# Seven half-size products in place of eight in the branch-mixing matmuls of a hybrid SSD / RG-LRU layer

## What was changed

Each product of a slab (256 columns, 2048 rows) with 384 tokens is taken as a product of 2 x 2 blocks, and Strassen's scheme in Winograd's form computes it with seven block products. The blocks are the two halves of the slab's columns by the two halves of the depth (8 of the 16 blocks of 128, `HK`), and the two halves of the tokens (192, `HT`). A block product is 8 matmuls of 192 columns into half a bank.

- The block sums on the activation side (`moving_sums`, VectorE: three into new buffers `tx`, `ty`, `th`, a fourth in place, for `xnT` on GpSimd) are made once per branch. Those on the weight side (`weight_sums`: three, `last_weight_sum`: a fourth after the first product has read its block) are made for every slab, some in place, some in `s_blk`.
- The results are put together by ScalarE (`e1`, a copy) and VectorE (`combine`, `finish`), the sigmoid is taken in place, and `mixed` lies in two places.
- The order of the 32 slabs is now a list, `UNITS`: gate_m and o_m of all columns first, the gate two slabs ahead, then gate_r and o_r. Their code is written out, not looped.
- In the RG-LRU groups the gate matmuls stand ahead of the group's last slab, and the last two gelus behind Tanh. In the last group VectorE makes sums of `xnT`, the first two units' weight sums and the scaling for `rstdB` at three places of its sequence (`between`).
- The first slab of `w_o` is asked for when the last but one unit is done. The tail rows lie in the place of `Y`, and VectorE waits for their stores ahead of its additions to the residual.

```diff
+        HK, HT = KC // 2, T // 2
+        tx = [v3(arena[:, keep.at + 1536 * (1 + i):keep.at + 1536 * (2 + i)], HK) for i in range(3)]
...
+        ty = [v3(arena[:, 3 * SLABF + 1536 * i:3 * SLABF + 1536 * (i + 1)], HK) for i in range(3)]
+        th = [v3(arena[:, RY + 1536 * i:RY + 1536 * (i + 1)], HK) for i in range(3)]
+        CT0 = 3 * SLABF + 9216
+        UT = CT0 + 3 * 768
+        c_tile = [arena[:, CT0 + 768 * i:CT0 + 768 * (i + 1)] for i in range(3)]
+        e1 = arena[:, UT + 576:UT + 768]
+        s_blk = [[v3(slot[2][:, 2048 * p + 1024 * i:2048 * p + 1024 * (i + 1)], HK) for i in range(2)] for p in range(2)]
...
-        lru_rows = slot[5][:, 1536:1664]
-        tail_rows = arena[0:27, 4 * SLABF:4 * SLABF + NCONV * 128]
+        lru_rows = arena[:, RY + NCONV * 128:RY + NCONV * 128 + 128]
+        tail_rows = arena[0:27, RY:RY + NCONV * 128]
+        UNITS = []
+        for gate, out in (("gm", "om"), ("gr", "or")):
+            UNITS += [(gate, 0), (gate, 1)]
+            for i in range(8):
+                UNITS += [(out, i)] + ([(gate, i + 2)] if i < 6 else [])
+        NU = len(UNITS)
+        PRODS = 7
...
-            with sp.Fori(0, 8) as i:
-                sp.wait_ge(proj_done, 72)
-                load_slab(0, w_in, i * SLAB + OFF_GM, mix_mm, 8 * i + 1)
-                sp.wait_ge(proj_done, 74)
-                load_slab(1, a["w_out_m"], i * SLAB, mix_mm, 8 * i + 2)
-                load_slab(0, w_in, i * SLAB + OFF_GR, mix_mm, 8 * i + 4)
-                load_slab(1, a["w_out_r"], i * SLAB, mix_mm, 8 * i + 6)
-            sp.wait_ge(mix_mm, 66)
+            for u, (kind, i) in enumerate(UNITS):
+                w, at = {"gm": (w_in, OFF_GM), "gr": (w_in, OFF_GR), "om": (a["w_out_m"], 0), "or": (a["w_out_r"], 0)}[kind]
+                if u < 2:
+                    sp.wait_ge(proj_done, 72 + 2 * u)
+                else:
+                    sp.wait_ge(prod_done, PRODS * (u - 1))
+                sp.dma_start(slab[u % 2], cols(w, at + i * SLAB)).then_inc(slab_loaded[u % 2], 16)
+            sp.wait_ge(prod_done, PRODS * (NU - 1))
             with sp.Fori(0, 4) as i:
                 load_slab(0, a["w_o"], i * 512, wo_mm, 6 * i + 1)
+                sp.wait_ge(prod_done, PRODS * NU)
                 load_slab(1, a["w_o"], i * 512 + SLAB, wo_mm, 6 * i + 3)
...
-            pool.wait_ge(mix_mm, 4 * KC + 2)
+            pool.wait_ge(tx_ready, 1)
+            pool.wait_ge(proj_done, 72 + 2)
+            pool.tensor_tensor(xnT[:, 0:HK, HT:T], xnT[:, HK:KC, HT:T], xnT[:, 0:HK, HT:T], ALU.subtract).then_inc(tx3_ready, 1)
+            pool.wait_ge(prod_done, PRODS * NU)
...
+                gelu(4)
+                gelu(5)
...
+                gelu(6)
+                gelu(7)
...
+            for u, (kind, i) in enumerate(UNITS):
+                act.wait_ge(prod_done, PRODS * u + 4)
+                if u:
+                    act.wait_ge(c_ready, u)
+                A(e1, banks[4 * (u % 2) + 1][:, 0:HT], ACT.Copy).then_inc(e1_done, 1)
+                if u and UNITS[u - 1][0] in ("gm", "gr"):
+                    g_tile = c_tile[UNITS[u - 1][1] % 2]
+                    A(g_tile, g_tile, ACT.Sigmoid).then_inc(gate_sig, 1)
...
+            def moving_sums(x, t, ready, third):
+                t1, t2, t4 = t
+                link(TT(t1, x[:, 0:HK, HT:T], x[:, 0:HK, 0:HT], ALU.subtract))
+                link(TT(t2, x[:, HK:KC, HT:T], t1, ALU.subtract))
+                op = TT(t4, x[:, HK:KC, 0:HT], t2, ALU.subtract)
+                if third:
+                    link(op)
+                    op = TT(x[:, 0:HK, HT:T], x[:, HK:KC, HT:T], x[:, 0:HK, HT:T], ALU.subtract)
+                op.then_inc(ready, 1)
...
+            def weight_sums(u):
+                a11, a12, a21, a22 = quarters(u)
+                s1, s2 = s_blk[u % 2]
+                dve.wait_ge(slab_loaded[u % 2], 256 + 16 * (u // 2 + 1))
+                TT(s1, a21, a22, ALU.add).then_inc(s_ready, 1)
+                dve.wait_ge(s_ready, 4 * u + 1)
+                TT(s2, s1, a11, ALU.subtract).then_inc(s_ready, 1)
+                TT(a21, a11, a21, ALU.subtract).then_inc(s_ready, 1)
+            def last_weight_sum(u):
+                a11, a12, a21, a22 = quarters(u)
+                dve.wait_ge(prod_done, PRODS * u + 1)
+                dve.wait_ge(s_ready, 4 * u + 3)
+                TT(a12, a12, s_blk[u % 2][1], ALU.subtract).then_inc(s_ready, 1)
...
+                dve.wait_ge(e1_done, u + 1)
+                if UNITS[u][0] == "or" and UNITS[u][1]:
+                    dve.wait_ge(mix_done, UNITS[u][1])
+                link(TT(halves(at, UT + 384), spread_mid(e1, 2), v3(banks[b][:, 0:T], 2), ALU.add))
+                link(TT(arena[:, UT + 192:UT + 384], arena[:, UT + 384:UT + 576], banks[b + 1][:, HT:T], ALU.add))
+                dve.wait_ge(prod_done, PRODS * u + 5)
+                link(TT(halves(at + 576, UT), v3(arena[:, UT + 192:UT + 576], 2), spread_mid(banks[b + 2][:, 0:HT], 2), ALU.add))
+            def finish(u):
+                kind, i = UNITS[u]
+                c, b = c_tile[tile_of(u)], 4 * (u % 2)
+                dve.wait_ge(prod_done, PRODS * u + 7)
+                TT(c[:, 192:576], arena[:, UT:UT + 384], banks[b + 3][:, 0:T], ALU.add).then_inc(c_ready, 1)
+                if kind == "om":
+                    dve.wait_ge(c_ready, u + 1)
+                    link(TT(v3(c, 2), v3(c, 2), spread_mid(rstdB, 2), ALU.mult))
+                    dve.wait_ge(gate_sig, i + 1)
+                    link(TT(mixed(2 * i, 2), v3(c, 2), v3(c_tile[i % 2], 2), ALU.mult))
+                if kind == "or":
+                    dve.wait_ge(c_ready, u + 1)
+                    dve.wait_ge(gate_sig, 8 + i + 1)
+                    link(TT(c, c, c_tile[i % 2], ALU.mult))
+                    TT(mixed(2 * i, 2), mixed(2 * i, 2), v3(c, 2), ALU.add).then_inc(mix_done, 1)
+            def between(n):
+                if n == 0:
+                    dve.wait_ge(conv_done, 24 + 16 + 2)
+                    moving_sums(xnT, tx, tx_ready, False)
+                if n == 1:
+                    weight_sums(0)
+                    dve.wait_ge(rs_mm, 1)
+                    TS(rstdB, banks[6][:, 0:T], 1.0 / D, EPS, ALU.mult, ALU.add).then_inc(rs_ms, 1)
+                if n == 2:
+                    last_weight_sum(0)
+                    weight_sums(1)
+            lru_group(GROUPS - 1, between)
             dve.wait_ge(rs_rt, 1)
             link(V.reciprocal(rstdB, rstdB))
-            with dve.Fori(0, 8) as i:
-                link.loop(i, 6)
-                for cc in range(2):
-                    dve.wait_ge(mix_mm, 8 * i + 2 + cc + 3)
-                    link(TT(t_m[cc], rstdB, banks[2 + cc][:, 0:T], ALU.mult))
-                    dve.wait_ge(mix_sig, 4 * i + cc + 1)
-                    link(TT(t_m[cc], t_m[cc], sg_m[cc], ALU.mult))
-                for cc in range(2):
-                    dve.wait_ge(mix_mm, 8 * i + 6 + cc + 3)
-                    dve.wait_ge(mix_sig, 4 * i + 2 + cc + 1)
-                    link(TT(t_r[cc], sg_r[cc], banks[6 + cc][:, 0:T], ALU.mult))
-                    TT(mixed[:, 2 * i + cc, :], t_m[cc], t_r[cc], ALU.add).then_inc(mix_done, 1)
-                link.end(8, 6)
+            dve.wait_ge(y_act, KC)
+            combine(0)
+            finish(0)
+            moving_sums(Y, ty, ty_ready, True)
+            last_weight_sum(1)
+            weight_sums(2)
+            combine(1)
+            for u in range(2, NU):
+                finish(u - 1)
+                last_weight_sum(u)
+                if u == NU // 2:
+                    dve.wait_ge(l_done, GROUPS + 1)
+                    moving_sums(H, th, th_ready, True)
+                if u + 1 < NU:
+                    weight_sums(u + 1)
+                combine(u)
+            finish(NU - 1)
...
+            dve.wait_ge(tails_stored, 96)
             dve.wait_ge(x_again, 16 * NT)
...
+                def lru_slab(s):
...
+                for s in range(3):
+                    lru_slab(s)
...
+                lru_slab(3)
             mm(banks[6][:, 0:T], ones, ss_acc, start=True, stop=True).then_inc(rs_mm, 1)
             pe.wait_ge(proj_free, 72 + 2)
...
-            with pe.Fori(0, 8) as i:
-                for s, rhs in enumerate((xnT, Y, xnT, H)):
-                    if s == 1:
-                        pe.wait_ge(l_sig, KC + 2)
-                        pe.wait_ge(y_act, KC)
-                    if s == 3:
-                        pe.wait_ge(l_done, GROUPS + 1)
-                        pe.wait_ge(rs_ms, 1)
-                    pe.wait_ge(slab_loaded[s % 2], 32 * i + (s // 2) * 16 + 256 + 16)
-                    for cc in range(2):
-                        pe.wait_ge(mix_done, 2 * i + cc + 1)
-                        for k in range(KC):
-                            last = mm(banks[2 * s + cc][:, 0:T], slab[s % 2][:, k, cc * 128:(cc + 1) * 128], rhs[:, k, :],
-                                      start=(k == 0), stop=(k == KC - 1))
```

(79 more changed lines are left out.)

26 lines of the change are left out of this document (18 added, 8 removed).

## The computation

```python
proj = xn @ lp['w_in']            # z, xbc, dt, gate_y, x_lru, gate_m, gate_r side by side
...
y_ssm = _rms_norm(y_ssm.reshape(b, L, SSM_INNER) * jax.nn.silu(z), lp['g_ssm'])
o_m = y_ssm @ lp['w_out_m']
xl, lconv_new = _causal_conv(x_lru, lconv0, lp['conv_r_w'], lp['conv_r_b'])
h, lru_new = _rg_lru(xl, lru0, lp['w_lru_a'], lp['b_lru_a'], lp['w_lru_x'], lp['b_lru_x'], lp['lru_lambda'])
o_r = (h * jax.nn.gelu(gate_y)) @ lp['w_out_r']
mixed = jax.nn.sigmoid(gate_m) * o_m + jax.nn.sigmoid(gate_r) * o_r
x = x + mixed @ lp['w_o']
```

## Where the time went without the edit

| | |
|---|---|
| median of 3 runs | 3235.22 us (3231.18 to 3235.81) |
| span of the profiled execution | 3231.3 us |
| TensorE busy | 2907.9 us (90%) |
| VectorE busy | 585.5 us (18%) |
| ScalarE busy | 345.4 us (11%) |
| GpSimd busy | 51.0 us (2%) |
| RG-LRU stage | 656 to 1017 us |
| mixing stage | 1017 to 1678 us |
| tails and output projection | 1678 to 1856 us |
| experts | 1930 to 2980 us |

### Its profile

How to read it: one execution, slowest core, us unless ns; L and a number is a source line. 1 busy time by engine, 2 the same in 40 slices (tenths; PEclk the granted TensorE clock), 3 DMA queues, 4 the chain that set the end, 5 groups by cost and what they waited for, 6 DMA issues and landing times.

```text
span 3231.3 us, 34069 instructions
## 1 busy us (share of the span) xinstructions
PE 2907.9 (90%) x14086; PEld 1892.7 (59%) x14086; DVE 585.5 (18%) x1118; ACT 345.4 (11%) x573; POOL 51.0 (2%) x76
## 2 busy tenths in 40 slices
PE   3989899999999999999999968888888888887697
PEld 2556565555555555555558865555545554554586
DVE  3243424224433000000000030000000000010311
ACT  2121121212222000000000010000000000000101
POOL 1000000000000000000000000000000000000000
PEclk8999999999999999999999969999999999999799
DMA  6252443322323333333333249999999999998422
GB/s 140 84 163 70 144 133 107 114 91 84 110 84 104 104 104 100 96 95 98 103 131 119 69 153 391 401 392 399 400 399 400 397 397 398 402 397 311 149 78 91
DMA packets 359592, 646.61 MB, mean 200 GB/s; under 512 B 7789, under 2 KB 196709, under 8 KB 340261
## 3 DMA queue, kind: packets, MB, share of 16 engines
q1 hardware_dynamic: 340944, 600.06, 52.0%
q0 software_dynamic: 6528, 27.54, 3.1%
q10 hardware_dynamic: 12090, 18.62, 1.6%
HBM read 616.16 MB, written 30.04 MB: 200 GB/s over the span
## 4 chain that ended last, share of the span: by engine, by line
PE 79%; DMA 14%; DVE 4%; issue 1%; ACT 1%; ACTq 0%; DVEq 0%; POOL 0%; POOLq 0%; SPq 0%
PE bank L1236 20%; PE bank L1135 13%; DMA arena<-in_w_exp_up_dram 12%; PE bank L1314 11%; PE bank L1206 8%; PE bank L1298 6%; PE bank L1348 5%; PE bank L1259 5%; PE bank L1332 4%; PE bank L1100 1%; DVE arena L886 1%; PE bank L1190 1%; DMA arena<-in_conv_r_w_dram 1%; PE bank L1350 1%; DMA arena<-in_state_ssm_dram 1%
## 5 line engine op out<-in xcount | busy, mean ns | idle before, releaser
L1236 PE MATMUL bank<-arena 128*128 128x384 f32 x2048 | 660.6, 486 | 0.0
L1314 PE MATMUL bank<-arena 128*64 128x256 f32 x4096 | 489.8, 402 | 109.6 <-DMA arena<-in_w_exp_up_dram 67.5
L1236 PEld LDWEIGHTS bank<-arena 128*128 128x128 f32 x2048 | 389.1, 190 | 271.4
L1314 PEld LDWEIGHTS bank<-arena 128*64 128x64 f32 x4096 | 313.2, 145 | 296.3 <-DMA arena<-in_w_exp_up_dram 74.7
L1135 PE MATMUL bank<-arena 128*128 128x384 f32 x1280 | 416.3, 488 | 0.0
L1135 PEld LDWEIGHTS bank<-arena 128*128 128x128 f32 x1280 | 243.9, 191 | 170.0 <-issue 3.3
L1206 PE MATMUL bank<-arena 128*128 128x384 f32 x1024 | 331.7, 486 | 3.0 <-ACT arena L570 3.0
L1206 PEld LDWEIGHTS bank<-arena 128*128 128x128 f32 x1024 | 194.3, 190 | 140.0 <-ACT arena L570 4.9
L1332 PE MATMUL bank<-arena 128*64 128x512 f32 x1024 | 230.1, 602 | 28.7 <-DVE arena L1046 25.1
L1298 PE MATMUL bank<-arena 128*128 128x128 f32 x1632 | 189.2, 278 | 9.2 <-DVE arena L1020 9.2
L1298 PEld LDWEIGHTS bank<-arena 128*128 128x128 f32 x1632 | 186.0, 194 | 15.5 <-issue 15.5
(11 more groups left out here) (287 smaller groups left out, 1350.5 us busy)
## 6 DMA issues: line engine op xcount, KB each, us to landing
arena<-in_w_exp_gate_dram SPq DMA_DIRECT2D x32, 4096.0 KB, 20.1
arena<-in_w_exp_up_dram SPq DMA_DIRECT2D x32, 4096.0 KB, 23.3
arena<-in_w_exp_down_dram SPq DMA_DIRECT2D x32, 4096.0 KB, 22.8
arena<-in_w_in_dram SPq DMA_DIRECT2D x48, 2048.0 KB, 8.3
arena<-in_w_out_m_dram SPq DMA_DIRECT2D x8, 2048.0 KB, 8.1
arena<-in_w_out_r_dram SPq DMA_DIRECT2D x8, 2048.0 KB, 8.1
arena<-in_w_o_dram SPq DMA_DIRECT2D x8, 2048.0 KB, 8.2
expert_rows<-arena ACTq DMA_DIRECT2D x64, 256.0 KB, 6.9
```

The source lines that it names most:

```text
L1236: last = mm(banks[2 * s + cc][:, 0:T], slab[s % 2][:, k, cc * 128:(cc + 1) * 128], rhs[:, k, :], start=(k == 0), stop=(k == KC - 1))
L1314: last = mm(banks[2 * x + i][h * SLOTS:(h + 1) * SLOTS, 0:FF // 2], xe[:, k, x * SLOTS:(x + 1) * SLOTS], w[:, k, h * (FF // 2):(h + 1) * ( ...
```

## Forecast, written ahead of the run

The prediction took TensorE's streaming to bound the mixing stage. Its terms, -78.8 - 3.0 + 1.2 + 6.1 + 2.2 - 1.6 = -73.9 us, took the median of 3235.22 to about 3161 us, range 3150 to 3190.

## Measured

New time over old: 0.9762, so faster.

The median fell from 3233.2 us (3228.0 to 3235.8, 4 runs: the three of before and one more) to **3155.7 us** (3154.3 to 3158.8, 4 runs): ratio 0.9762, 95% interval 0.9750 to 0.9774. The forecast was 3161 and its range 3150 to 3190. The profiled execution took 3158.84 us with a span of 3157.3, 74.0 us less than the span of before.

What follows compares the result with a forecast made beforehand.

Steps and rivals of the forecast that it cites:

- The products: Mixing stage: 3584 pairs of 192 columns at 162.3 ns stream for 581.7 us against 660.5, -78.8 us.
- The sums are covered: Steady state of the mixing: VectorE's sums, about 10 us of 18.2 per slab, have some 8 us of cover.
- The group borders: RG-LRU stage: moving gate matmuls ahead of the last slab removes three TensorE waits of 1.0 us, -3.0 us.
- The wait in the second unit: Entry to the mixing: TensorE waits from 63.0 to 69.1 for VectorE's fourth weight sum of unit 1, +6.1 us.
- covered at either end: Entry to the mixing: GpSimd's difference, below 1 to 3.4 us, fits between 27.5 and the fourth product at 37.0.
- Slow resumption: Mixing entry: TensorE resumes slowly after being idle, +2.2 us, 0 to 5.
- The variance step: Start of the mixing: TensorE's first product waits for VectorE's variance step, +1.2 us.
- Out of the stage: Mixing to output projection: no wait for the w_o transfer, tail transposes remain, 8.6 us instead of 10.2, -1.6 us.
- (b): Mixing: weight loads of 190 ns, one ending before the next begins, set the pace; 3252 us, slower; chance 0.05.
- (c): Mixing: a gap at each product's edge, 0.1 us for each of 224 products, 22 us; 3183 us; chance 0.12.
- (d): Mixing: 28 instruction fetches for the straight code each stop TensorE 2.9 us, 81 us; 3242 us, no gain; chance 0.03.

Runs made afterwards that it cites:

- split2: Kernel before with every mixing matmul cut into two of 192 columns, each with its own weight load: 3235.16 us, ratio 1.0014.
- split3: Kernel before with every mixing matmul cut into three of 128 columns, each with its own weight load: 3257.0 us in one run.
- sums_x3: Changed kernel with the first two weight sums of every slab written three times: 3160.64 us in one run.
- sides_only: Kernel before with only gate matmuls ahead of the last RG-LRU slab, two gelus behind Tanh, and the earlier first w_o slab: 3223.1 us, ratio 0.9974.
- pool_later: Changed kernel with GpSimd's difference of xn held until the first product is done: 3150.79 us, ratio 0.9744 to the kernel before.
- late_gates: Changed kernel with gate matmuls back behind the last RG-LRU slab and gelus back in one row: 3161.86 us, ratio 0.9783 to the kernel before.

## Looking back

### Why the prediction was right, and where its terms were off

- **The products: -78.8 us.** Right. 162.3 ns a pair was drawn between two rows; 162.5 was measured in the steady state and in split2. For 3584 pairs that is 582.4 us instead of 581.7. The Trainium skill, in "Perfetto Trace Analysis", section Identifying the Most-Contended Engine, judges TensorE's headroom by the share of peak arithmetic (MFU) and by the busy share of the weight loads; here the latter went from 59% to 99% of the stage (584.6 of 591 us in the records) with 50 ns of room left in each pair, as split3's 111.7 ns shows. For this kernel the spacing was the better measure.
- **The sums are covered: 0.** Right, and shown by sums_x3. The cover was estimated at 8 us. It is about 10: in the slab shown the second sum of the next unit (L969) is done at 1093.9, and TensorE asks for it one product, 2.6 us, after the slab's last product, which VectorE gets at 1101.37.
- **The group borders: -3.0 us.** Right in place: the three waits are gone, and the stage is 3.7 shorter. In sides_only they go as well. One remark in "Time and profile before" needs correcting for this: before, the chain did not run nearly always through matmuls in the RG-LRU stage. At the three borders it ran through VectorE's reciprocal (9.76 us from 751.90 on at the first), on which the prediction's account of these waits rests; after, it runs through matmuls there.
- **The wait in the second unit: +6.1 us.** Measured 5.7, but the agreement hides two errors that offset each other. The chain on VectorE was listed step by step from rows of an undisturbed VectorE and came to some 40 us from the variance step to the fourth sum (28.4 to 68.9 = 40.5); it took 1059.6 - 1019.1 = 40.5. In it the scaling step took 2.3 us more than listed, and the other steps together as much less. The step that failed is the one on GpSimd: I asked only whether GpSimd would be done in time, and "covered at either end" was right for that (3.43 us, by 1022.0, against 37.0 - 27.5 = 9.5 of room). What it does to its neighbour was not asked. The Trainium skill, "SBUF — State Buffer", section Who interferes with whom, says that a VectorE tensor_scalar in its two-port mode and a GpSimd instruction exclude each other, and that the later one blocks for the whole of the other. The trace, which names no mode, agrees: the step began at 1019.56, GpSimd ended at 1022.01, the step at 1022.83, 0.82 us later.

  The list also left unused what stands ahead of it: VectorE is idle for 13.29 us before the variance step, waiting for the row of ones, although ScalarE's Tanh (L661), which the scaling step needs, is done at 1003.4 (timeline of the changed kernel):

```profile
1001.90 1.47 ACT L661 ACTIVATE arena<-arena 128x1536 f32<-128x1536 f32 x1
...
1019.08 0.56 DVE L1018 TENSOR_SCALAR arena<-bank 128x384 f32<-128x384 f32 x1 [13.29 <-PE bank L1343]
```

  Scaling, reciprocal and the product behind them take 0.96 + 9.75 + 1.76 = 12.5 us undisturbed, so by this estimate they would fit into that idle time. No run tries it.
- **Slow resumption: +2.2 us.** Measured 551.12 - 3376 x 0.1625 = 2.5 us, and the granted clock is 0.50 (1.2 GHz) right behind the wait:

```profile
1038.00:1059.70 21.70, 16.06 (x99) 15.77 (x98) 21.23 (x23) 2.46 (x3) 0.00 (x0) 0.95 0.30 97
1059.70:1064.00 4.30, 4.24 (x13) 4.24 (x14) 4.23 (x6) 0.00 (x0) 0.00 (x0) 0.50 0.00 0
1064.00:1068.00 4.00, 4.00 (x25) 4.00 (x25) 1.69 (x4) 0.00 (x0) 0.00 (x0) 0.96 0.50 127
```

- **The variance step: +1.2 us.** Measured 1.65 - 0.65 = 1.0.
- **Out of the stage: -1.6 us, too small.** From the end of the last product (1059.76 + 551.12 = 1610.88) to the output projection it is 8.5 us where 8.6 were forecast. But the wait for w_o had also slowed the matmuls behind it: 12.31 us for 48 in the earlier trace rows. I used that row as the price of the new wait in the second unit, and did not book that the same price falls away here. The clock shows it, in the first 4 us of the output projection before and after (columns as above):

```profile
1687.90:1691.90 4.00, 4.00 (x11) 3.26 (x12) 0.00 (x0) 0.00 (x0) 3.99 (x7) 0.59 1.09 410
```

```profile
1619.35:1623.35 4.00, 4.00 (x19) 3.54 (x20) 0.00 (x0) 0.00 (x0) 3.88 (x7) 1.00 0.79 211
```

  After, 466 records take 100.84 us, 216.4 ns each, and all 768 take 166.04 us instead of 167.72. The term that was left out is 1.7 us.
- **Rivals (b), (c) and (d).** Rival (b) fell with split2 and split3; its 194 ns a load are in the groups by line of the kernel before, not in the earlier trace rows. No gap at product edges: a slab of 112 pairs has seven of them, and in the steady state it takes 18.20 us, which is the 162.5 ns a pair that split2 has with an edge every 32 pairs instead of every 16 and no sums to wait for. The code of the products was fetched in 28 of the page's 45 instruction fetches (DMA queues of the changed kernel, from the first product to the last: packets, MB, share of 16 engines' time), and the chain shows 3376 of the records without a gap.

```profile
q8 instruction: 28, 0.46, 0.3%
```

The touched stretches without the norm sum to -75.6 us where -73.9 was forecast. The 1.7 us of the output projection make the difference; the other terms were off by up to 0.8 us each, and these errors cancel. By the medians it is -77.5, with an interval of the ratio that stands for 73 to 81 us.

### What to carry to other kernels

Seven block products in place of eight paid here because three things held: TensorE's streaming was the only bound of the stage, the half-size matmul stayed well above the shortest spacing seen (162.5 ns against 111.7), and VectorE had idle time that fits the sums in the order in which they are due. With the sums seven times over the last of the three no longer held, and the kernel lost more than it had gained. Read the price of a shape that the trace lacks from the spacing of its neighbours, not from durations of single records. Then list the vector engine's chain into the new stage with due times, and ask what runs beside each step: the largest loss of the change, 8 us, lay there, and moving a sum of 1.2 us ahead and a reciprocal of 2.5 us back removed it.

### What the runs showed of the hardware

- fp32 weight loads overlap one another in the records: in split3 loads of 192 ns follow each other every 111.7 ns, in split2 loads of 190 ns every 162.5 ns. The busy share of the loads is then full in both, though one spacing is nearly half as long again as the other.
- A VectorE tensor_scalar of 1536 elements took 3.27 us where a GpSimd tensor_tensor had started 0.98 us before it (changed kernel), and 0.95 us without it (pool_later). The reciprocal of 1536 elements took 9.75 us beside it (pool_later) and alone.
- An idle time of TensorE of 5.7 us cost 2.5 us more at half clock (changed kernel); one of 8.0 us was followed by 4 us at 0.50 (late_gates). There the next wait was for VectorE's chain, and it was shorter by about what the clock had taken.
- Written-out code of 3584 pairs (28 fetches) ran at 162.5 ns a pair, as evenly as the loop of split2.
